# Hybrid decoder step on eight cores: column groups of 512, 264 and 256, the sample's state on other engines and in other phases, and another way to the last root

### What does this kernel compute?

```python
mod = silu(c) @ w_ada + b_ada                        # six vectors of 1024, for the prompt and each sample
sh1, sc1, gt1, sh2, sc2, gt2 = split(mod, 6)
h = rmsnorm(x, g_norm1) * (1 + sc1) + sh1
q, k, vm, o, ig, fg, u, vs = split_cols(h @ w_in)    # v, k and the gates are needed for all tokens before a core's own
h_ml, C, n, m = mlstm_chunkwise(q, k, vm, ig, fg, C0, n0, m0)
#   for a sample:  C_new = wd * C + wg * outer(v, k);   n_new = wd * n + wg * k      (per head, 4 heads of 128)
mix = concat(rmsnorm(h_ml) * sigmoid(o), gelu(u) * (W_s @ layernorm(gelu(vs)) + b))
x = x + gt1 * (mix @ w_out)
h2 = rmsnorm(x, g_norm2) * (1 + sc2) + sh2
a, b = split(h2 @ w_gate_up)                         # 2 x 2816 columns
x = x + gt2 * ((silu(a) * b) @ w_down)
y = rmsnorm(x, g_final)                              # x * 1/sqrt(mean(x*x) + eps) * g_final
```

### Which lines change?

- The column groups are 512, 264 and 256 wide instead of 384, 344 and 304. All four heads of v lie in the first group. The third tile has three groups instead of four. A tile is taken out of PSUM in four instructions instead of five. `thin_sb` shares its memory with `CN`.
- One of the two copies of the conditioning rows at the start goes from ScalarE to VectorE.
- The sample's n and C: GpSimd's six passes are gone. ScalarE scales the old n and C, one head in each of the first four steps of the out phase; VectorE adds the new part in eight instructions of 128 columns in the up phase; GpSimd sends the results at step 10 of the up phase.
- The last root: the own tokens' part is `Sqrt` on ScalarE, with its table loaded ahead by `root_table`, and `reciprocal` on VectorE. The sample's column is squared, summed and rooted (GpSimd) behind it. The parts of y go out over two queues (SyncE and ScalarE), the sample's y last.

```diff
-WINS = ((0, 3 * P), (3 * P, 3 * P + 344), (3 * P + 344, KVG))
-WIN = 3 * P
+WINS = ((0, HW), (HW, HW + 264), (HW + 264, KVG))
+WIN = HW
...
+STATE_OUT_AT = 10
...
+        n_new = place("n_new", [P, H, P], F32, XR + RAW_SLOTS * KT * P * 4)
...
-        CN = new("CN", [H, PN])
+        CN_AT = take(H * PN * 4)
+        CN, thin_sb = place("CN", [P, H, PN], F32, CN_AT), place("thin_sb", [P, WIN], F32, CN_AT)
...
             if t != 2:
                 return [(w, win_bank(t, w)[:, 0:win(w)[1]], win(w)[0]) for w in range(3)]
-            w1, w2 = WINS[1][1] - WINS[1][0], WINS[2][1] - WINS[2][0]
-            cut = WINS[2][0] + 512 - w1
-            return [(0, bank[6][:, 0:win(0)[1]], win(0)[0]), (1, bank[7][:, 0:w1], win(1)[0]),
-                    (2, bank[1][:, w1:512], slice(WINS[2][0], cut)), (2, bank[2][:, w2:w2 + KVG - cut], slice(cut, KVG))]
+            n = win(2)[1]
+            return [(0, bank[6][:, 0:win(0)[1]], win(0)[0]), (1, bank[7][:, 0:win(1)[1]], win(1)[0]),
+                    (2, bank[2][:, n:2 * n], win(2)[0])]
...
-            sp.wait_ge(sem("ys_done"), 1)
-            sp.dma_start(ys_out, y_s[:, :]).then_inc(sem("y_out"), 16)
-            for n in range(Y_PARTS):
+            for n in range(0, Y_PARTS, 2):
                 ks = slice(Y_CUTS[n], Y_CUTS[n + 1])
                 sp.wait_ge(sem("y_done"), n + 1)
                 sp.dma_start(y_out[:, ks, :], y_sb[:, ks, :]).then_inc(sem("y_out"), 16)
...
-            def sample_normaliser():
-                tt(prod[:, 1], heads(rows_b[:, 0, :]), each(wi_s), ALU.mult)
-                link(tt(prod[:, 0], k_row[:, :, :], each(wg_s), ALU.mult))
-                link(tt(heads(rows_b[:, 0, :]), prod[:, 1], prod[:, 0], ALU.add))
-                pool.dma_start(ns_out, rows_b[0:1, 0, :]).then_inc(sem("state_out"), 16)
-                pool.dma_start(ms_out, s_w[0:1, 1, :]).then_inc(sem("state_out"), 16)
-
-            def sample_state():
-                tt(prod[:, 1], C0[:, :, :], each(wi_s), ALU.mult)
-                tt(prod[:, 2], prod[:, 0], each(vS[:, :]), ALU.mult).then_inc(sem("s_state"), 1)
-                pool.wait_ge(sem("s_state"), 1)
-                link(tt(C0[:, :, :], prod[:, 1], prod[:, 2], ALU.add))
-                pool.dma_start(cs_out, C0[:, :, :]).then_inc(sem("state_out"), 16)
...
-            sample_normaliser()
-            sample_state()
+            pool.dma_start(ms_out, s_w[0:1, 1, :]).then_inc(sem("state_out"), 16)
...
-            def roots(n):
+            def roots(n, cols):
                 pool.wait_ge(sem("rs_m"), n + 1)
-                power("rs_c", rs_c[:, 0:3], rs_m[:, 0:3], 3)
+                power("rs_c", rs_c[:, cols], rs_m[:, cols], cols.stop - cols.start)
 
 
             for n in range(KT):
@@ -686,17 +671,20 @@
                     .then_inc(sem("h2_s"), 1)
                 if n < KT - 1:
                     norm_sum(n, 0)
-            roots(0)
-
-            pool.wait_ge(sem("state_out"), 96)
-            pool.sem_inc(sem("kv_free"), 1)
+            roots(0, slice(0, 3))
+
             for i in range(FT):
+                if i == STATE_OUT_AT:
+                    pool.wait_ge(sem("s_new"), 2)
+                    pool.dma_start(ns_out, n_new[0:1, :, :].rearrange("p h e -> p (h e)")).then_inc(sem("state_out"), 16)
+                    pool.dma_start(cs_out, C0[:, :, :]).then_inc(sem("state_out"), 16)
 
                 pool.wait_ge(sem("act_hi"), i + 1)
                 tt(act_lo[:, i, :], up_b[:, i % 2, :], act_hi[:, i, :].bitcast(F32), ALU.subtract).then_inc(sem("act_lo"), 1)
+            pool.wait_ge(sem("state_out"), 96)
             for n in range(KT - 1):
                 norm_sum(n, KT)
-            roots(1)
+            roots(1, slice(2, 3))
...
-            keep_row(0)
-            keep_row(1)
+            act.wait_ge(sem("c_ps"), 2)
+            act.activation(pair(c_rows[:, 1, :]), c_row_ps(1), ACT.Copy).then_inc(sem("c_rows"), 1)
...
-                act.activation(v[:, 0:3, 0:P], ps[0].rearrange("p (h e) -> p h e", h=3), ACT.Copy)
-                act.activation(v[:, 3, 0:P], ps[1][:, 0:P], ACT.Copy)
-                act.activation(tile[:, VW:VW + n1], ps[1][:, P:P + n1], ACT.Copy)
-                at = VW + n1
-                if t == 2:
-                    n = ps[2].shape[1]
-                    act.activation(tile[:, at:at + n], ps[2], ACT.Copy)
-                    at, n2 = at + n, n2 - n
-                act.activation(tile[:, at:KVW], ps[-1][:, 0:n2], ACT.Copy)
-                act.activation(g, ps[-1][:, n2:n2 + NG], ACT.Copy).then_inc(sem("kv_evac"), 1)
+                act.activation(v[:, :, 0:P], heads(ps[0]), ACT.Copy)
+                act.activation(tile[:, VW:VW + n1], ps[1], ACT.Copy)
+                act.activation(tile[:, VW + n1:KVW], ps[2][:, 0:n2], ACT.Copy)
+                act.activation(g, ps[2][:, n2:n2 + NG], ACT.Copy).then_inc(sem("kv_evac"), 1)
...
+            def sample_old(h):
+
+                if h == 0:
+                    act.wait_ge(sem("s_prod"), 3)
+                    act.wait_ge(sem("cms_ps"), TO)
+                w = s_w[:, 5, h:h + 1]
+                act.activation(n_new[:, h, :], heads(rows_b[:, 0, :])[:, h, :], ACT.Copy, scale=w)
+                act.activation(C0[:, h, :], C0[:, h, :], ACT.Copy, scale=w).then_inc(sem("s_old"), 1)
...
-                if n == 0:
-
-                    act.wait_ge(sem("s_state"), 1)
                 act.wait_ge(sem("x1_s"), n + 1)
                 act.activation(sq[:, n % 2, :], x1[:, n, :], ACT.Square, scale=D ** -0.5).then_inc(sem("sq"), 1)
+                if n < H:
+                    sample_old(n)
...
+            def root_table():
+
+                act.activation(junk[:, 0:1], eps_c[:, 0:1], ACT.Sqrt)
+
             def final_square(n):
 
                 act.wait_ge(sem("x2"), n + 1)
+                width = OWN if n == KT - 1 else NX
 
                 if n == 1:
                     act.wait_ge(sem("sum_ps"), 1)
                 else:
                     act.wait_ge(sem("sq_added"), KT - 1 + max(n - 1, 0))
-                act.activation(sq[:, n % 2, :], x1[:, n, :], ACT.Square, scale=D ** -0.5).then_inc(sem("sq"), 1)
+                act.activation(sq[:, n % 2, 0:width], x1[:, n, 0:width], ACT.Square, scale=D ** -0.5).then_inc(sem("sq"), 1)
 
                 act.activation(y_sb[:, n, :], x1[:, n, 0:OWN], ACT.Copy, scale=prm[:, C_GF + n:C_GF + n + 1])\
                     .then_inc(sem("y_gain"), 1)
@@ -1007,7 +995,18 @@
 
                     if piece == 0 and n > 0:
                         final_square(n - 1)
+            root_table()
             final_square(KT - 1)
+            act.wait_ge(sem("sum_ps"), 2)
+            act.activation(rs_m[:, 0:TO], banks[:, 4:4 + TO, 0], ACT.Sqrt, bias=eps_c[:, 0:1]).then_inc(sem("y_root"), 1)
+            act.wait_ge(sem("x2"), KT + 1)
+            act.activation(sq[:, (KT - 1) % 2, OWN:NX], x1[:, KT - 1, OWN:NX], ACT.Square, scale=D ** -0.5)                .then_inc(sem("sq"), 1)
+            for n in range(1, Y_PARTS, 2):
+                ks = slice(Y_CUTS[n], Y_CUTS[n + 1])
+                act.wait_ge(sem("y_done"), n + 1)
+                act.dma_start(y_out[:, ks, :], y_sb[:, ks, :]).then_inc(sem("y_out"), 16)
+            act.wait_ge(sem("ys_done"), 1)
+            act.dma_start(ys_out, y_s[:, :]).then_inc(sem("y_out"), 16)
...
             scale(0)
+            ve.tensor_copy(pair(c_rows[:, 0, :]), c_row_ps(0)).then_inc(sem("c_rows"), 1)
...
-            def norm_mean(n):
-                ve.wait_ge(sem("sum_ps"), n + 1)
-                tsc(rs_m[:, 0:TO + 1], banks[:, 4:4 + TO + 1, 0], EPS, None, ALU.add).then_inc(sem("rs_m"), 1)
+            def norm_mean(n, cols):
+                ve.wait_ge(sem("sum_ps"), 1 if n == 0 else 3)
+                tsc(rs_m[:, cols], banks[:, 4 + cols.start:4 + cols.stop, 0], EPS, None, ALU.add).then_inc(sem("rs_m"), 1)
...
-            norm_mean(0)
+            norm_mean(0, slice(0, TO + 1))
             ve.wait_ge(sem("row_ps"), 1)
             link(ve.tensor_copy(rs2[:, :], bank[7][:, 0:OWN]))
-            ve.wait_ge(sem("kv_free"), 1)
+
+            def sample_new(i):
+
+                part, h = divmod(i, H)
+                ve.wait_ge(sem("s_old"), H)
+                if i == 0:
+                    link(tt(s_w[:, 2, :], s_w[:, 6, :], vS[:, :], ALU.mult))
+                dst, row = ((n_new, 6), (C0, 2))[part]
+                ins = stt(out=dst[:, h, :], in0=k_row[:, h, :], scalar=s_w[:, row, h:h + 1], in1=dst[:, h, :], op0=ALU.mult,
+                          op1=ALU.add)
+                if h == H - 1:
+                    ins.then_inc(sem("s_new"), 1)
...
+                if s % 2 == 0 and 0 <= s // 2 - 2 < 2 * H:
+                    sample_new(s // 2 - 2)
...
-                stt(out=x1[:, n, 0:OWN], in0=ps[:, 0:OWN], scalar=gt2[:, 0, n:n + 1], in1=x1[:, n, 0:OWN], op0=ALU.mult,
-                    op1=ALU.add)
```

(57 more changed lines are left out.)

### Where does the old version spend its time?

One profiled execution on the slowest core, in us unless ns is written; L12 is line 12 of the kernel. 1 busy time (PEld: TensorE's weight loads), 2 busy tenths in 40 slices (PEclk: granted clock), 3 DMA queues, 4 the chain that ended last, 5 costly groups with the idle time before them and its releaser, 6 DMA issues.

```text
span 511.3 us, 9727 instructions; the slowest of 8 cores (509.1 to 511.3 us)
## 1 busy us (share of the span) xinstructions
PE 494.6 (97%) x3735; PEld 486.2 (95%) x3735; DVE 399.3 (78%) x792; ACT 234.6 (46%) x442; POOL 132.0 (26%) x183
## 2 busy tenths in 40 slices
PE   6999999999999999999999799999999999999993
PEld 5999998799999999999998799999999999999993
DVE  3876977889998758956899885987777777779962
ACT  4454342234442156636455564654545456444430
POOL 3000134224433010014439394221121112111110
PEclk9899999999999999999999999999999999999996
DMA  7992999597985112594335566475657986168702
GB/s 194 298 300 81 295 318 280 193 302 237 305 286 173 42 42 83 170 269 160 124 85 145 184 196 184 159 220 186 193 177 172 330 288 178 45 224 290 254 1 82
DMA packets 30366, 99.06 MB, mean 194 GB/s; under 512 B 4208, under 2 KB 6384, under 8 KB 30320
## 3 DMA queue, kind: packets, MB, share of 16 engines
q1 hardware_dynamic: 25408, 81.34, 50.7%
q0 software_dynamic: 3184, 11.28, 6.8%
q10 hardware_dynamic: 1728, 5.81, 3.9%
HBM read 96.84 MB, written 1.58 MB: 192 GB/s over the span
## 4 chain that ended last, share of the span: by engine, by line
PE 86%; DVE 6%; issue 3%; ACT 2%; DMA 1%; POOLq 0%; POOL 0%; DVEq 0%; SPq 0%; ACTq 0%
PE banks L1793 14%; PE banks L1794 14%; PE banks L1795 14%; PE banks L1713 10%; PE banks L1714 10%; PE banks L1715 10%; PE banks L1728 3%; PE banks L1729 2%; PE banks L1837 2%; PE banks L1733 2%; DVE w_lo L1216 1%; DMA col<-ada_cols 1%; DVE mix_lo L1442 1%; PE banks L1668 1%; ACT w_hi L872 1%
## 5 line engine op out<-in xcount | busy, mean ns | idle before, releaser
L1793 PE MATMUL banks<-h_hi,w_lo 128*128 128x260 f32 (+1 forms) x480 | 136.9, 285 | 1.1 <-DVE w_lo L1216 1.1
L1794 PE MATMUL banks<-h_lo,w_hi 128*128 128x260 f32 (+1 forms) x480 | 135.5, 282 | 0.0
L1795 PE MATMUL banks<-h_hi,w_hi 128*128 128x260 f32 (+1 forms) x480 | 135.4, 282 | 0.0
L1216 DVE TENSOR_TENSOR w_lo<-raw,w_hi 128x1024 fp32r<-128x1024 f32 (+1 forms) x92 | 112.4, 1223 | 24.6 <-ACT w_hi L872 24.5
L872 ACT ACTIVATE w_hi<-raw 128x1024 fp32r<-128x1024 f32 (+1 forms) x92 | 95.4, 1039 | 76.6 <-PE banks L1795 68.1
L1713 PE MATMUL banks<-kw_hi,xp_lo 128*128 128x384 f32 (+2 forms) x312 | 101.7, 326 | 0.0
L1714 PE MATMUL banks<-kw_lo,xp_hi 128*128 128x384 f32 (+2 forms) x312 | 99.8, 320 | 0.0
L1715 PE MATMUL banks<-kw_hi,xp_hi 128*128 128x384 f32 (+2 forms) x312 | 99.8, 320 | 0.0
L1793 PEld LDWEIGHTS banks<-h_hi,w_lo 128*128 128x128 f32 x480 | 90.3, 188 | 1.3 <-issue 1.3
L1794 PEld LDWEIGHTS banks<-h_lo,w_hi 128*128 128x128 f32 x480 | 90.6, 189 | 0.0
L1795 PEld LDWEIGHTS banks<-h_hi,w_hi 128*128 128x128 f32 x480 | 90.5, 189 | 0.0
(11 more groups left out here) (342 smaller groups left out, 854.5 us busy)
## 6 DMA issues: line engine op xcount, KB each, us to landing
raw<-w_up SPq DMA_DIRECT2D x44, 512.0 KB, 4.8
col_w<-ada_cols SPq DMA_DIRECT2D x43, 512.0 KB, 6.7
x_rows<-xr POOLq DMA_DIRECT2D x16, 512.0 KB, 7.4
raw<-w_in SPq DMA_DIRECT2D x16, 512.0 KB, 4.0
raw<-w_down SPq DMA_DIRECT2D x16, 448.0 KB, 5.9
xp_both<-xT ACTq DMA_DIRECT2D x11, 512.0 KB, 5.6
kw_raw<-kvg SPq DMA_DIRECT2D x8, 516.0 KB, 12.6
raw<-w_out SPq DMA_DIRECT2D x8, 512.0 KB, 3.6
```

The costliest lines, as they stand in the source:

```text
L1216: tt(w_lo[W_SLOT[r]][:, 0:n, :], raw[r % RAW_SLOTS][:, 0:n, :], w_hi[W_SLOT[r]][:, 0:n, :].bitcast(F32), ALU.subtract).then_inc(sem("lo_do ...
L1793: mm(out, wlo[:, kw, :], xhi[:, kx, :], start=start and n == 0, stop=False)
L1794: mm(out, whi[:, kw, :], xlo[:, kx, :], start=False, stop=False)
L1795: ins = mm(out, whi[:, kw, :], xhi[:, kx, :], start=False, stop=stop and n == len(ks) - 1)
```

### How long did it take before?

| | |
|---|---|
| time, median of 2 runs | 512.76 us (512.71 to 512.80) |
| the profiled execution's own time | 513.08 us |
| its span on the slowest core (all cores) | 511.3 us (509.1 to 511.3) |
| TensorE (PE) busy | 494.6 us, 97% of the span |
| VectorE (DVE) busy | 399.3 us, 78% |
| ScalarE (ACT) busy | 234.6 us, 46% |
| GpSimd (POOL) busy | 132.0 us, 26% |
| chain that ended last, by engine | PE 86%, DVE 6%, issue 3%, ACT 2%, DMA 1% |
| mean granted TensorE clock of the slowest core | 0.989 of full speed |
| DMA | 99.06 MB, mean 194 GB/s |

### What did the forecast say?

The prediction took TensorE, busy 97% of the span, to bound the kernel. Savings of 1.9 (column groups) + 0.2 (start) + 3.5 (mixing) + 1.0 (tail) = 6.6 us gave 506.2 us, between 503.6 and 509.0.

### Faster or slower?

Change in run time: -1.6%.

The changed kernel takes 504.69 us (median of 9 runs) against 513.05 us for the kernel before, timed beside it (median of 8). The ratio is 0.984, 95% interval 0.983 to 0.985: 8.4 us less. The forecast was 506.2 us, in a range of 503.6 to 509.0. A few executions (one of these 9, at 528.3 us) ran with a clearly lower clock on some cores; the medians in this document include them, the ratios and intervals leave them out.

What follows compares the result with a forecast made beforehand.

Steps and rivals of the forecast that it cites:

- The mixing: Mixing: GpSimd's passes delay VectorE's four low parts, TensorE waits 3.8 us for w_lo; without the passes 3.5 us comes back.
- The narrow fourth group: First three tiles: the third tile's last group as one of 256 columns saves 0.08 us per product, 24 products, 1.9 us.
- The doubt that arriving weights would pace the slices: First slices: transfers of weights may pace them and eat part of the 1.9 us; part of the way to 514 us.
- Wider groups elsewhere keep the sum: Column groups outside the third tile's last group: sum of columns and count stay the same, so no gain was counted.
- The start: Ahead of the first split: ScalarE makes one copy less, but weights land about then; 0.2 us allowed, without a row.
- The tail: Last root: Sqrt and reciprocal, about 0.2 us each, replace GpSimd's 0.88 us; VectorE's new instruction costs 0.16; net 1.0 us.
- The instructions that replace GpSimd's passes, in the out and up phases, lie in slack: Out and up phases: replacement instructions of 0.3 us fall into slack of ScalarE and VectorE, with no cost counted.

### Why was the prediction right: VectorE was held by GpSimd's passes, and two terms were sized too small?

The forecast was 506.2 us, 6.6 us less; measured were 504.69 us, 8.4 us less. The main cause is the one it named: GpSimd's passes over the sample's state held up VectorE's two-input instructions in the mixing, and TensorE waited for them. Moving the sample's C and n away from GpSimd alone gave 508.65 us for 513.2, 4.6 us, over half of the gain. The other large part is the column groups (3.2 us alone). Both came out larger than forecast: the time landed in the range with the mechanisms right and two terms too small.

- **The mixing: cause right, size too small (3.5 us forecast, 4.7 measured).** Before, VectorE's four low parts of the mixing took 5.06 us beside GpSimd's passes of 1.2 to 1.35 us each, and 1.43 us in the changed kernel, which has no such passes. That GpSimd's passes as such do this is shown by putting products of the same shape, with results that nobody reads, back into the changed kernel: 510.64 us for 504.69 us, low parts at 5.79 us, TensorE waiting 5.0 us. Fills of the same length at the same place, which read nothing, left 504.82 us. The Trainium skill, "SBUF — State Buffer", section "Who interferes with whom", says what these two runs point to: a VectorE instruction with two SBUF inputs contends with a GpSimd instruction that reads SBUF, not with one that only writes. The traces agree: the low part with both inputs in SBUF took 0.86 us beside a pass and 0.41 without one, while in the kernel before VectorE's product with one input in PSUM kept its 0.47 us inside a GpSimd pass (279.95 to 280.42, within the pass of 279.63 to 280.93; first rows below). The size was missed because the forecast took the 3.8 us in three stops that the list of TensorE's waits shows, less a little. A stop costs more than its entry there: a matmul's modelled 0.28 us covers the first part of the gap behind it. Before the change two neighbours start at 289.12 and 289.47 us (last rows below): that counts as 0.07 us of idle time, though the second came 0.23 us later than the usual distance of 0.12. Taken by the starts, the four stops cost 1.27, 1.50, 1.51 and 0.23 us, 4.5 us together. The stretch from the first slab of the core's own columns to the down phase went from 217.0 to 212.3 us, and with the state moved alone as well: 4.7 us.
- **The narrow fourth group: cause right, size too small (1.9 us forecast, 3.2 measured, interval 2.4 to 4.0).** The third tile's last group was two pairs of matmuls of 168 and 136 columns (0.40 us together) and is now one pair of 256 columns (0.23 us). A slice of the first three tiles (one eighth of their contraction) went from 4.50 to 4.24 us, 2.1 us over eight slices, and the other tiles gave 0.4 us. The rest was no term of the forecast, and why it came is open: in the kernel before the slowest core, one with a lower mean clock, was 1.0 to 2.3 us longer than the longest core with a mean granted clock of 0.992 or more; with the groups alone it was at most 0.4 us. The doubt that arriving weights would pace the slices was borne out in part: on the slowest cores no later slice waited more than 0.3 us, but in the changed kernel others waited up to 1.5 us for them.
- **"Wider groups elsewhere keep the sum": nearly.** The forecast put the other 13 tiles, with the same sum of columns, at nothing. They took 157.0 us for 157.4, on all eight cores; why 0.4 us was won there was not followed up.
- **The start (0.2 us forecast, for one copy less on ScalarE ahead of the first products): open.** With ScalarE making both copies again the changed kernel took 505.41 us, 0.985 of before against 0.984, with overlapping intervals.
- **The tail (1.0 us forecast): right within what can be told.** It was 1.0 us in the traces of core 0 and 0.9 us (0.1 to 1.7) with the tail changed alone. For the last root, Sqrt on ScalarE and reciprocal on VectorE took 0.26 and 0.17 us where GpSimd took 0.88.
- **The instructions that replace GpSimd's passes, in the out and up phases, lie in slack: right.** The up phase took 128.4 us for 128.3 before, the out phase 2.0 us less, and TensorE has no wait in either.

The timeline of the kernel before, first GpSimd and VectorE:

```profile
279.63 1.30 POOL L625 TENSOR_TENSOR prod<-C,s_w 128x512 f32<-128x512 f32 x1
...
279.95 0.47 DVE L1461 SCALAR_TENSOR_TENSOR mixt<-banks,prm,sigT 128x256 f32<-128x256 f32 x1
280.35 0.86 DVE L1442 TENSOR_TENSOR mix_lo<-mixt,mix_hi 128x256 fp32r<-128x256 f32 x1
```

then PE, around the four stops:

```profile
278.79 0.28 PE L1795 MATMUL banks<-h_hi,w_hi 128*128 128x258 f32 x1
280.18 0.36 PE L1793 MATMUL banks<-h_hi,w_lo 128*128 128x258 f32 x1 [1.10 <-DVE w_lo L1216]
...
283.01 0.28 PE L1795 MATMUL banks<-h_hi,w_hi 128*128 128x258 f32 x1
284.63 0.39 PE L1793 MATMUL banks<-mix_hi,w_lo 128*128 128x258 f32 x1 [1.34 <-DVE w_lo L1216]
...
286.05 0.28 PE L1795 MATMUL banks<-mix_hi,w_hi 128*128 128x258 f32 x1
287.68 0.39 PE L1793 MATMUL banks<-mix_hi,w_lo 128*128 128x258 f32 x1 [1.35 <-DVE w_lo L1216]
...
289.12 0.28 PE L1795 MATMUL banks<-mix_hi,w_hi 128*128 128x258 f32 x1
289.47 0.39 PE L1793 MATMUL banks<-mix_hi,w_lo 128*128 128x258 f32 x1
```

The parts measured alone add up to 8.7 us (3.2 + 4.6 + 0.9) for 8.4 measured together, within their intervals.

### What carries over to other kernels?

Look at what GpSimd does while VectorE is on the path: where instructions of one shape take several times as long beside GpSimd's work (here 1.27 us on average for 0.36), GpSimd's work costs time on the path even if nobody waits for it. Move it to a stretch where VectorE has slack, or to another engine (here ScalarE took part of it); a dummy of the same shape, and one that only writes, tell in two runs whether this is the cause. Take what a stall costs from the distance between starts on both sides of it, and look at what small remainders of a tiling cost: two matmuls of 136 and 168 columns took 0.20 us here where one of 256 takes 0.12.

### What did the runs show of the hardware?

A matmul of 136 or 168 columns cost 0.10 us at the full clock, one of 256 to 264 columns 0.12 us, one of 304 0.14 us and one of 512 0.23 us. From 512 to 256 columns the cost nearly halves; from 168 to 136 it doesn't fall. The Trainium skill, "TensorE: Matmul & The Clock Gate", section "Back-to-back issue gap", has the spacing in a stream of weight loads and matmuls set by both together. A cost that stops falling with the columns is in line with that; its figure of 131 ns for 512 columns is not what these float32 rows show (0.23 us).

In six of the eight profiled executions some cores run a part of the stretch from 12 to 16 us at the clock level of 1.2 GHz, so that its granted clock is about 0.6 of full speed on average. Below are three cores of the kernel before and, behind them, one of the changed kernel:

```profile
core 0: us, PE busy (x), PEclk, DMA share, GB/s
12.00:16.00 4.00, 4.00 (x19) 0.58 1.00 279
...
core 2: us, PE busy (x), PEclk, DMA share, GB/s
12.00:16.00 4.00, 4.00 (x29) 1.00 0.97 288
...
core 7: us, PE busy (x), PEclk, DMA share, GB/s
12.00:16.00 4.00, 4.00 (x29) 1.00 0.99 329
```

```profile
core 7: us, PE busy (x), PEclk, DMA share, GB/s
12.00:16.00 4.00, 3.18 (x10) 0.57 1.00 331
```

It follows a wait for the first weights (2.7 us on core 0 before, 4.0 us on core 7 after; core 0 after, with 2.5 us, had a granted clock of 0.61), but not every wait is followed by it: core 3 of before waited 2.5 us and kept the full clock. The first slice took 6.07 us on core 0 before (11.51 to 17.58) and 4.53 us on core 3 (12.34 to 16.87), so the low clock cost about 1.5 us. The two cores of the kernel before that had the low clock (granted 0.58 and 0.60) began the other tiles at 49.1 and 49.2 us, the six others at 46.7 to 48.4 us, and these two had the longest spans, 511.3 us. The longest span of the others was 510.1 us, so here the low clock at the start made about 1.2 us of the metric; with the column groups alone no core of the profiled execution had it, and the cores lay within 0.9 us of each other.
